# Cross attention's query and output projections as three fp32r passes

### Which function is being tuned?

```python
def memory_cross_attention(h, m, w_q, w_kv, q_qk_g, k_qk_g, w_o):
    B, S, _ = h.shape
    M = m.shape[1]
    q = rms_norm((h @ w_q).reshape(B, S, CROSS_HEADS, CROSS_HEAD_DIM), q_qk_g)
    kv = m @ w_kv
    k = rms_norm(kv[..., :D_MODEL].reshape(B, M, CROSS_HEADS, CROSS_HEAD_DIM), k_qk_g)
    v = kv[..., D_MODEL:].reshape(B, M, CROSS_HEADS, CROSS_HEAD_DIM)
    s = jnp.einsum('bshd,bmhd->bhsm', q, k, preferred_element_type=jnp.float32) * (CROSS_HEAD_DIM ** -0.5)
    p = jax.nn.softmax(s, axis=-1).astype(v.dtype)
    o = jnp.einsum('bhsm,bmhd->bshd', p, v).reshape(B, S, D_MODEL)
    return o @ w_o
...
        x = x + jnp.concatenate([a_out, r_out], axis=-1) @ w_out[l]
        hc = rms_norm(x, cross_norm_g[l])
        m = rms_norm(mem, mem_norm_g[l])
        x = x + memory_cross_attention(hc, m, cross_w_q[l], cross_w_kv[l], cross_q_qk_g[l],
                                       cross_k_qk_g[l], cross_w_o[l])
        hm = rms_norm(x, moe_norm_g[l])
        x = x + hierarchical_moe(hm, router_w_group[l], router_b_group[l], router_w_expert[l],
                                 router_b_expert[l], expert_w_gate[l], expert_w_up[l], expert_w_down[l])
```

### Which lines change?

`w_cq` and `w_co` become three fp32r passes. ScalarE rounds the four units of each, VectorE makes the low parts, the norm ahead of `w_cq` splits its output, and the head outputs are split too: ScalarE writes the rounded part from PSUM, and VectorE subtracts it from the same bank. The order of `w_cq`'s four products stays. The experts' units in slots 10 to 14 wait for `w_co`'s last product, since the rounded weights of `w_co` lie in that memory.

```diff
+                    if name.startswith("moe") and 10 <= slots[0] < 15:
+                        late = ("w_co.1.1",)
...
-        high_places = {"w_in": (16768, 18816, 22400, 24448), "w_fin": (20480, 22528, 14336, 16384, 18432)}
+        high_places = {"w_in": (16768, 18816, 22400, 24448), "w_cq": (11008, 13056, 15104, 17152),
+                       "w_co": (19200, 17152, 6912, 8960), "w_fin": (20480, 22528, 14336, 16384, 18432)}
...
+        def rounded_chunk(pe, name, c, t, ring, x_ready):
+            tok = slice(t * P, (t + 1) * P)
+            ps = fill(pe, ring, f"{name}.{c}.{t}")
+            for n, (c_, k0) in enumerate(parts_of(name)):
...
+                for k in range(k0, k0 + kt):
+                    if (k - k0) % (kt // 2) == 0 and t == 0:
+                        pe.wait_ge(sem("w_low"), COUNT_FROM[name] + 2 * n + 1 + (k - k0) // (kt // 2))
+                    if k % 4 == 0:
+                        x_ready(t, k // 4)
+                    mm = three_passes(ps[:, 0:w_], (hT_high[:, k, tok], hT_low[:, k, tok]),
+                                      (high[:, k - k0], low[:, k - k0]), k == 0, k == KD - 1)
+            mm.then_inc(full[ring], 1)
...
@@ mixA_act, behind its last copies
+            act.wait_ge(sem("ro_gated"), T)
+            for n in range(4) if "B" in phases else ():
+                part_high_act(act, "w_cq", n)
@@ mixA_dve, behind its last heads
-            residual_dve(dve, "w_out", lambda: norm_dve(dve, "b", "cross_norm_g", tiles=(0,)))
+            for n in range(4) if "B" in phases else ():
+                part_low_dve(dve, "w_cq", n)
+            residual_dve(dve, "w_out", lambda: norm_split_dve(dve, "b", "cross_norm_g", 0))
@@ cross_pe
-            norm_linear(pe, "b", "w_cq", D, "AD", first=False, between=lambda: queries(0))
+            rounded_linear(pe, "b", "w_cq", "AD", [(0, 0), (1, 0), (0, 1), (1, 1)],
+                           {(0, 1): lambda: norm_pe(pe, "b", tiles=(1,)), (1, 1): lambda: queries(0)})
             scores(0)
             queries(1)
             scores(1)
-            out_linear(pe, "w_co", mixT, outputs, lambda: norm_pe(pe, "c", tiles=(0,)))
+            for t in range(T):
+                outputs(t)
+                for c in range(2):
+                    if t and c:
+                        norm_pe(pe, "c", tiles=(0,))
+                    rounded_chunk(pe, "w_co", c, t, "D", lambda t, half: await_moved(pe, f"coT.{t}.{half}"))
@@ cross_act
             norm_act(act, "b", X, ready=after_residual(act, "w_out"))
+            part_high_act(act, "w_co", 0)
...
+            part_high_act(act, "w_co", 1)
...
+            probabilities(0)
+            peek(act, "cqT.1.1")
+            part_high_act(act, "w_co", 2)
+            probabilities(1)
...
+                if t == 0:
+                    peek(act, "cscore.1.1")
+                    part_high_act(act, "w_co", 3)
                 for hp in range(2):
                     ps = take(act, "A", f"coT.{t}.{hp}")
-                    nc.scalar.copy(mixT[:, 4 * hp:4 * hp + 4, t * P:(t + 1) * P],
-                                   ps[:, :].rearrange("p (k n) -> p k n", k=4)).then_inc(moved["A"], 1)
+                    nc.scalar.copy(hT_high[:, 4 * hp:4 * hp + 4, t * P:(t + 1) * P],
+                                   ps[:, :].rearrange("p (k n) -> p k n", k=4)).then_inc(sem("co_high"), 1)
@@ cross_dve
-            norm_dve(dve, "b", "cross_norm_g", tiles=(1,))
+            norm_split_dve(dve, "b", "cross_norm_g", 1)
+            part_low_dve(dve, "w_co", 0)
...
             headsT_dve(dve, "cqT", cqT, "cross_q_qk_g", (1,))
+            part_low_dve(dve, "w_co", 1)
             scores_max(1)
...
+            divide(0)
+            part_low_dve(dve, "w_co", 2)
+            divide(1)
+            output_low(0)
+            part_low_dve(dve, "w_co", 3)
             dve.wait_ge(sem("gains_in"), 80)
-            residual_dve(dve, "w_co", lambda: norm_dve(dve, "c", None, tiles=(0,), gains=gain_c))
+            residual_dve(dve, "w_co", lambda: norm_dve(dve, "c", None, tiles=(0,), gains=gain_c), lambda: output_low(1))
```

More of the change, by code:

```diff
@@ L485, in three_passes @@
             return nc.tensor.matmul(out, lhsT[1], rhs[0], start=False, stop=last)
-        high_places = {"w_in": (16768, 18816, 22400, 24448), "w_fin": (20480, 22528, 14336, 16384, 18432)}
-        COUNT_FROM = {"w_in": 0, "w_fin": 20, "w_rk": 44, "a": 0, "d": 4, "f": 8}
-        HIGHS_FROM = {"w_in": 0, "w_fin": 10, "w_rk": 22}
+        high_places = {"w_in": (16768, 18816, 22400, 24448), "w_cq": (11008, 13056, 15104, 17152),
+                       "w_co": (19200, 17152, 6912, 8960), "w_fin": (20480, 22528, 14336, 16384, 18432)}
+        COUNT_FROM = {"w_in": 0, "w_cq": 20, "w_co": 28, "w_fin": 36, "w_rk": 60,
+                      "a": 0, "b": 4, "d": 8, "f": 12}
+        HIGHS_FROM = {"w_in": 0, "w_cq": 10, "w_co": 14, "w_fin": 18, "w_rk": 30}
         def parts_of(name):
@@ L529, in norm_split_dve @@
                                         ALU.subtract).then_inc(sem("x_low"), 1)
+        def rounded_chunk(pe, name, c, t, ring, x_ready):
+            tok = slice(t * P, (t + 1) * P)
+            ps = fill(pe, ring, f"{name}.{c}.{t}")
+            for n, (c_, k0) in enumerate(parts_of(name)):
+                if c_ != c:
+                    continue
+                whole = f"{name}.{c}.{k0}"
+                _, _, kt, w_ = views[whole]
+                released[unit_at[whole]] = f"{name}.{c}.1"
+                high, low = part_high(name, n), unit_view(whole, True)
+                for k in range(k0, k0 + kt):
[6 more added lines that the diff above has]
+            mm.then_inc(full[ring], 1)
@@ L531, in rounded_linear, with x_ready @@
         def rounded_linear(pe, u, name, rings, order, ahead_of={}):
+            def x_ready(t, half):
+                pe.wait_ge(sem("x_low"), COUNT_FROM[u] + 2 * t + half + 1)
             rest = range(2, parts_of(name)[-1][0] + 1)
             for c, t in order + [(c, t) for c in rest for t in range(T)]:
-                if (c, t) == order[1]:
-                    norm_pe(pe, u, tiles=(1,))
                 if (c, t) in ahead_of:
                     ahead_of[c, t]()
-                tok = slice(t * P, (t + 1) * P)
@@ L540, in rounded_linear @@
[L540 to L554, removed]
@@ L555, in rounded_linear @@
-                mm.then_inc(full[rings[t]], 1)
+                rounded_chunk(pe, name, c, t, rings[t], x_ready)
         rows_in = view(11264, P)
@@ L697, in mixA_pe @@
             keep_running(pe, 9, width=P)
-            rounded_linear(pe, "a", "w_in", "AD", [(0, 0), (0, 1), (1, 0), (1, 1)])
+            rounded_linear(pe, "a", "w_in", "AD", [(0, 0), (0, 1), (1, 0), (1, 1)],
+                           {(0, 1): lambda: norm_pe(pe, "a", tiles=(1,))})
             if "B" in phases:
@@ L1112, in outputs @@
                     mm.then_inc(full["A"], 1)
-                await_moved(pe, f"coT.{t}.1")
-            norm_linear(pe, "b", "w_cq", D, "AD", first=False, between=lambda: queries(0))
+            rounded_linear(pe, "b", "w_cq", "AD", [(0, 0), (1, 0), (0, 1), (1, 1)],
+                           {(0, 1): lambda: norm_pe(pe, "b", tiles=(1,)), (1, 1): lambda: queries(0)})
             scores(0)
@@ L1135, in cross_act, with probabilities @@
                 heads_act(act, "cq", cq, H, 208, (t,))
-            for t in range(T):
+            part_high_act(act, "w_co", 1)
+            def probabilities(t):
                 for hp in range(2):
@@ L1197, in cross_dve, with divide @@
             headsT_dve(dve, "cqT", cqT, "cross_q_qk_g", (1,))
+            part_low_dve(dve, "w_co", 1)
             scores_max(1)
-            for t in range(T):
+            def divide(t):
                 for hp in range(2):
@@ L1206, in cross_dve, with output_low @@
                     nc.vector.tensor_tensor(csc[:, h2, t], csc[:, h2, t], bc(r, S, 2), ALU.mult).then_inc(sem("cprob"), 1)
+            def output_low(t):
+                for hp in range(2):
+                    ps = peek(dve, f"coT.{t}.{hp}")
+                    dve.wait_ge(sem("co_high"), 2 * t + hp + 1)
+                    h4, tok = slice(4 * hp, 4 * hp + 4), slice(t * P, (t + 1) * P)
+                    nc.vector.tensor_tensor(hT_low[:, h4, tok], ps[:, :].rearrange("p (k n) -> p k n", k=4),
+                                            hT_high[:, h4, tok].bitcast(F32), ALU.subtract).then_inc(moved["A"], 1)
+            divide(0)
[3 more added lines that the diff above has]
+            part_low_dve(dve, "w_co", 3)
             dve.wait_ge(sem("gains_in"), 80)
-            residual_dve(dve, "w_co", lambda: norm_dve(dve, "c", None, tiles=(0,), gains=gain_c))
+            residual_dve(dve, "w_co", lambda: norm_dve(dve, "c", None, tiles=(0,), gains=gain_c), lambda: output_low(1))
         pe_fns.append(("B", cross_pe)); act_fns.append(("B", cross_act))
@@ L1922, in turn_qk @@
                         mm.then_inc(full["D"], 1)
```

(3 more changed lines are left out.)

### Where does the old version spend its time?

How to read it: one execution, slowest core, us unless ns; L and a number is a source line. 1 busy time by engine, 2 the same in 40 slices (tenths; PEclk the granted TensorE clock), 3 DMA queues, 4 the chain that set the end, 5 groups by cost and what they waited for, 6 DMA issues and landing times.

```text
span 1290.8 us, 20413 instructions
## 1 busy us (share of the span) xinstructions
PE 1181.2 (92%) x8767; PEld 861.0 (67%) x8767; DVE 734.8 (57%) x1181; ACT 247.5 (19%) x427; POOL 92.5 (7%) x86
## 2 busy tenths in 40 slices
PE   6999999899876669999999999899999889999997
PEld 5855644556433334996588888667779884788886
DVE  5547521223211113665788777776966667877774
ACT  5412201221000003433100000435222011100000
POOL 2010000010000000120000000000300532000000
PEclk9999999999988889999999999999989999999999
DMA  9653135187999999532855560336100318656500
GB/s 343 217 190 130 66 119 207 66 319 301 421 421 417 422 421 398 188 140 98 293 176 185 193 196 1 98 131 212 41 3 4 101 36 268 234 184 195 195 1 32
DMA packets 106497, 247.24 MB, mean 192 GB/s; under 512 B 7121, under 2 KB 61408, under 8 KB 93986
## 3 DMA queue, kind: packets, MB, share of 16 engines
q1 hardware_dynamic: 106212, 245.71, 52.2%
q0 software_dynamic: 144, 0.15, 0.0%
q10 hardware_dynamic: 46, 0.01, 0.0%
HBM read 244.80 MB, written 1.05 MB: 190 GB/s over the span
## 4 chain that ended last, share of the span: by engine, by line
PE 82%; DMA 8%; DVE 5%; SPq 2%; ACT 2%; issue 1%; POOL 0%; DVEq 0%
PE bank L483 14%; PE bank L485 14%; PE bank L484 14%; PE bank L348 9%; DMA arena<-expert_w_gate 8%; PE bank L334 6%; PE bank L2442 4%; PE bank L1351 4%; PE bank L1366 2%; SPq L304 1%; PE bank L2336 1%; PE bank L1402 1%; PE bank L2418 1%; PE bank L1793 1%; PE bank L446 1%
## 5 line engine op out<-in xcount | busy, mean ns | idle before, releaser
L483 PE MATMUL bank<-work_rounded,work_rounded 128*128 128x512 f32 (+2 forms) x704 | 275.7, 392 | 9.7 <-DVE work_rounded L1727 5.2
L485 PE MATMUL bank<-work_rounded,work_rounded 128*128 128x512 f32 (+2 forms) x704 | 271.0, 385 | 0.0
L484 PE MATMUL bank<-ring_w_rounded,work_rounded 128*128 128x512 f32 (+2 forms) x576 | 222.1, 386 | 0.0
L483 PEld LDWEIGHTS bank<-work_rounded,work_rounded 128*128 128x128 f32 x704 | 132.2, 188 | 35.8 <-issue 5.7
L485 PEld LDWEIGHTS bank<-work_rounded,work_rounded 128*128 128x128 f32 x704 | 132.2, 188 | 24.4
L484 PEld LDWEIGHTS bank<-ring_w_rounded,work_rounded 128*128 128x128 f32 x576 | 109.1, 189 | 18.7 <-issue 0.2
L348 PE MATMUL bank<-arena 128*128 128x512 f32 x256 | 112.1, 594 | 3.1 <-ACT arena L1152 1.4
L1351 PE MATMUL bank<-arena 128*32 128x256 f32 x896 | 71.8, 441 | 44.9 <-DMA arena<-expert_w_gate 36.6
L1727 DVE TENSOR_TENSOR ring_w_rounded<-arena,work_rounded 128x1024 fp32r<-128x1024 f32 x84 | 102.9, 1225 | 2.9
L1245 ACT ACTIVATE arena<-bank 128x256 f32<-128x256 f32 x52 | 20.0, 385 | 416.3 <-PE bank L485 336.4
L1726 DVE CAST work_rounded<-arena 128x1024 fp32r<-128x1024 f32 (+1 forms) x140 | 93.7, 669 | 0.3
(11 more groups left out here) (416 smaller groups left out, 1630.2 us busy)
## 6 DMA issues: line engine op xcount, KB each, us to landing
arena<-expert_w_up SPq DMA_DIRECT2D x29, 1024.0 KB, 21.5
arena<-expert_w_down SPq DMA_DIRECT2D x28, 1024.0 KB, 26.2
arena<-expert_w_gate SPq DMA_DIRECT2D x27, 1024.0 KB, 17.3
arena<-ffn_w_gate SPq DMA_DIRECT2D x22, 1024.0 KB, 5.5
arena<-ffn_w_up SPq DMA_DIRECT2D x22, 1024.0 KB, 8.1
arena<-ffn_w_down SPq DMA_DIRECT2D x22, 1024.0 KB, 5.0
arena<-hy_w_in SPq DMA_DIRECT2D x12, 856.0 KB, 12.5
arena<-w_in SPq DMA_DIRECT2D x8, 1024.0 KB, 13.7
```

Source lines behind the costliest of these rows:

```text
L483: nc.tensor.matmul(out, lhsT[0], rhs[0], start=first, stop=False)
L484: nc.tensor.matmul(out, lhsT[0], rhs[1], start=False, stop=False)
L485: return nc.tensor.matmul(out, lhsT[1], rhs[0], start=False, stop=last)
```

### How long did it take before?

| what | us |
|---|---|
| median of three runs | 1294.11 (1293.96 to 1295.61) |
| profiled execution, its own time | 1292.58 |
| its span | 1290.8 |
| TensorE busy | 1181.2 (92%) |
| VectorE busy | 734.8 (57%) |
| ScalarE busy | 247.5 (19%) |
| TensorE's share of the chain that ended last | 82% |
| share of DMA in that chain, on the experts' gate weights | 8% |
| one VectorE subtraction for a weight's low part (L1727, 128x1024) | 1.225 |
| one ScalarE copy or scaling of 128x512, 128x1024 | 0.59, 1.15 |

### What did the forecast say?

TensorE was taken to bound both projections: 16 us saved, less 0.7 and 0.4, plus 0.7, ended cross attention about 15.5 us earlier. With at most 1 us lost at the fence, about 14.7 us remained: 1279.4 us, range 1277.0 to 1285.0.

### Did it help?

The edit saved 0.82% of the run time.

| kernel | median us (runs) | ratio to the kernel before, 95% interval |
|---|---|---|
| changed, first series of runs | 1284.31 (4) | 0.9918 [0.9895, 0.9941] |
| changed, second series, beside the last experiment | 1285.04 (6) | 0.9935 [0.9911, 0.9959] |

The kernel before took 1294.86 us and 1293.32 us in the same two series, so the change is worth 8 to 11 us, 0.65 to 0.8%. Runs of one kernel spread by about 0.7% along with TensorE's mean granted clock: in the second series the kernel before took 1290.1 us at a mean of 0.973 and 1298.9 us at 0.966.

A forecast was written before the change was run, and what follows sets the result against it.

The forecast's parts named there:

- TensorE bounds both projections, and what it saves, the end saves: Query and output projections: the chain of waits runs through their matmuls almost without a gap, 13.73 and 14.00 us.
- Three passes take 0.61 us, so 16 us are saved: Both projections: three passes at 0.20 us replace 0.86 us, saving about 0.25 us on each of 64 matmuls, 16 us.
- ScalarE's roundings and VectorE's subtractions hide in idle time: Eight roundings of 2.1 us and sixteen subtractions of 1.2 us fall under mixer's output projection, query products and softmax.
- the longer split of the second tile: Ahead of the second token tile's query product: the split takes about 0.7 us longer than the plain norm.
- the saved wait for the last head copy: Output projection: the second tile's product no longer waits for the last head copy, a gain of 0.7 us.
- the 0.4 us counted for the norm between the last two output products: End of output projection: the next norm is not ready between the last two products, costing some 0.4 us.
- The later fence on the experts' loads: Experts' prefetch: nine units, about 22.4 us, start behind the last output product and end at the release; at most 1 us lost.
- All behind cross attention moves by the same amount: Router, experts and everything later: the whole DMA-bound stream and all behind it move earlier by about 14.7 us.

The follow-up runs named there:

- the last experiment: The changed kernel with idle TensorE products added in its waits (softmax and router), against the changed kernel beside it: 1281.38 us against 1285.04 us.

### Why was the prediction right in direction and too large?

The change gained 8 to 11 us because TensorE bounds the two projections and now needs 0.68 us where a plain fp32 product of 128x512 needs 0.86 us: 0.18 us on each of 64 products, 11.4 us. Adding a fourth pass to the changed kernel put about 14 us back (1298.5 us), and doing the query projection alone gained 4.5 us. The forecast was 1279.4 us, 14.7 us less; the time is 1284.31 us and 1285.04 us in two series of runs, just inside the stated range of 1277 to 1285 in the first and 0.04 us above it in the second. It came so near only because the range left 5.6 us on that side; one term of the sum alone was 4.6 us too large.

- *TensorE bounds both projections, and what it saves, the end saves.* Right. Every pass shows on the path at nearly its full 0.227 us.
- *Three passes take 0.61 us, so 16 us are saved.* This is the step that failed. The 0.20 us per pass came from a row of the first projection's last chunk, whose products are 448 columns wide, not 512; the line of the chain doesn't show the shape, and the timeline does. Over 512 columns a pass takes 0.227 us, three take 0.68 us, and the saving is 11.4 us instead of 16. With the clock undisturbed, cross attention got 11.9 us shorter (71.7 to 71.8 us against 83.6), not 15.5. The Trainium skill, "TensorE: Matmul & The Clock Gate", Part 2, "Step-by-step: what each phase is for", says that a product's throughput is set by the columns fed in, one per cycle; the trace agrees in direction, 0.203 us at 448 and 0.227 us at 512.
- *ScalarE's roundings and VectorE's subtractions hide in idle time.* Right in the sum, not in every place. ScalarE took 1.9 us and VectorE 1.2 us for each, the longer split of the second tile cost the 0.7 us that was counted, and the saved wait for the last head copy gave its 0.7 us; the 0.4 us counted for the norm between the last two output products measured under 0.1 (0.94 us instead of 0.87). But two of the subtractions, 2.27 us, lie on the chain in the softmax, where the forecast had them hidden. The output projection still starts 6.93 us behind the last score product where it started 7.40 us behind it, so they cost nothing against the kernel before; what they keep it from gaining was not measured.
- *The later fence on the experts' loads (those into slots 10 to 14 wait for the last output product) loses at most 1 us.* Right, and even that is not there: on the kernel before, the fence alone left the time at a ratio of 1.0000 [0.9978, 1.0022] and router and experts at 218.7 us against 218.5; letting three of the five slots go 6.4 us earlier in the changed kernel gained nothing.
- *All behind cross attention moves by the same amount.* Not in the two traces of the changed kernel: router and experts took 222.1 and 220.8 us where they took 218.5. In both TensorE fell to a granted clock of 0.50, 1.2 GHz, in the router, and in the first in the softmax too, which made cross attention 1.5 us longer (73.3 us against 71.8). The first slots came free 2.1 and 0.5 us later behind cross attention than before; the other 1.5 and 1.8 us were lost over 130 us later, in the last two rounds of that stretch. With idle products of TensorE in the waits of softmax and router the clock stayed at 1.00 there, router and experts took 218.55 us, and the time was 1281.4 us against 1285.0 measured beside it, a difference whose two intervals overlap. The prediction had no term for any of that, 5.2 us in the first trace and 2.3 in the second, beside the 4.6 us of the price (16 less 11.4). The Trainium skill says in "TensorE: Matmul & The Clock Gate", Part 1, "What's actually happening", that the lower clock is the default and that activity lifts it; the filled waits agree with that.
- The traces of the kernel before and of the changed one also differ where the code does not: the kernel before lost 1.6 us around 118 to 122 us at the lower clock, and more behind 800 us. Such stretches lie in other places from one execution to the next, which is why single spans (10.3 us apart) should not be added up to the last tenth.

Open stays what costs those 1.5 and 1.8 us in the experts. From the release to the end of the experts it is 197.4 and 197.7 us in the two traces of the changed kernel and 195.9 us before, but 134 us behind the release all three have come equally far. So the router's clock delays the release and is not shown to cost the rest; the waits for the gate weights and the products behind them, which grew there, were not tried apart.

Whether TensorE falls to the lower clock is not the change's alone. With only the later fence added to the kernel before, and the same instructions on TensorE, it fell in the softmax, and cross attention took 87.9 us instead of 83.6. In the router it fell in all four traces with a three-pass query projection and no further products added, and in none of the other four; that is a tendency, which one or two traces of each kernel do not settle.

### What carries over to other kernels?

Take the price of a pass from a row with the same shape: ask for the timeline, or for groups by form, before a mean or a line of the chain goes into a sum that it enters 192 times. Three fp32r passes beat plain fp32 at 512 columns by a fifth (0.68 against 0.86 us), a fourth pass gives it all back. Look at the granted clock of the stretches with short waits on the path, in more than one trace of each kernel, before a difference of a few microseconds is put down to a change; where the clock drops there, idle products in the waits can be tried (here the median fell by 3.7 us, with intervals that overlap).

### What did the runs show of the hardware?

A plain fp32 product of 128x512 runs as two instructions of 0.43 us, an fp32r pass as one of 0.227 us. In softmax and router TensorE's clock fell to 0.50 behind waits none of which was longer than 2 us: in the first trace of the change the engine had waits of 1.92 and 1.07 us ahead of the fall at 226 us, and in the router of 0.60 and 0.94 us ahead of the fall at about 274 us. The same waits do not always bring it: the kernel before had 1.92 and 1.07 us in its softmax and 0.59 and 0.94 us in its router, and its clock stayed at 1.00 in both. The mean granted clock of a run goes with its time: the kernel before with the later fence took 1287.9 us at 0.975, 1293.2 us at 0.971 and 1298.6 us at 0.966.
